# One transfer in place of two for the first pair of a middle quad, in a two-layer decoder with 32 experts

### What does this kernel compute?

```python
def expert_block(args):
    xb, e = args
    hu = xb @ w_in[e]                  # 1024 x 1024, 4 MB
    return (jax.nn.silu(hu[:, :EXPERT_FF]) * hu[:, EXPERT_FF:]) @ w_out[e]   # 512 x 1024, 2 MB
# N_GROUPS 4 x EXPERTS_PER_GROUP 8 = 32 experts in each of DEPTH = 2 layers, top 2 of one group for a token
```

### What does the change do?

In the middle quads pair 0 is loaded whole, by one transfer, after `up_done`, as the other three pairs are; TensorE waits for one semaphore of the pair instead of two. The count of loads on slot 1 follows.

```diff
-SPLIT_LOADS = QUADS - 3
...
-            return (2 if s < 2 else 1) + (1 + SPLIT_LOADS if s == 1 else 0 if s % 2 else QUADS) + 1
+            return (2 if s < 2 else 1) + (1 if s == 1 else 0 if s % 2 else QUADS) + 1
...
                         else:
-                            sp.wait_ge(rows_done, it * UN + (P0 + u))
                             if last_quad(it, u):
+                                sp.wait_ge(rows_done, it * UN + (P0 + u))
                                 load_last_up()
                                 load_last_down()
                                 continue
-                            load_pair(e0, 0, loaded[0], (0, KD // 2))
                             sp.wait_ge(up_done, it * (2 * UN) + 2 * (P0 + u))
-                            load_pair(e0, 0, loaded[1], (KD // 2, KD))
-                            for x in range(1, GRP):
+                            for x in range(GRP):
                                 load_pair(e0 + x, x, loaded[2 * x])
...
-                                else:
-                                    pe.wait_ge(loaded[1], it * (16 * UN) + 16 * ((loads(MIX1 + 1) if layer else 3) + u - 1))
                                 pairs_in()
```

### Where does the old version spend its time?

One profiled execution on the slowest core, in us unless ns is written; L12 is line 12 of the kernel. 1 busy time (PEld: TensorE's weight loads), 2 busy tenths in 40 slices (PEclk: granted clock), 3 DMA queues, 4 the chain that ended last, 5 costly groups with the idle time before them and its releaser, 6 DMA issues.

```text
span 1154.2 us, 12221 instructions
## 1 busy us (share of the span) xinstructions
PE 827.1 (72%) x5182; PEld 398.1 (34%) x5182; DVE 269.7 (23%) x497; ACT 147.0 (13%) x336; POOL 24.0 (2%) x27
## 2 busy tenths in 40 slices
PE   9999999673727282819789999968281919190968
PEld 8965655230303030303134565523030303030312
DVE  3565573010101010101038746301010101010101
ACT  2011212010101010101021251201010101010101
POOL 1000110000000000000002100000000000000000
PEclk9999999895959595959899999989595959595989
DMA  9994398999999999999999828899999999999997
GB/s 348 283 337 203 145 411 367 428 429 428 432 426 436 422 434 428 430 426 426 425 417 403 366 92 364 355 428 433 426 432 427 433 426 435 424 432 428 426 424 278
DMA packets 44105, 447.63 MB, mean 388 GB/s; under 512 B 3440, under 2 KB 5784, under 8 KB 23832
## 3 DMA queue, kind: packets, MB, share of 16 engines
q1 hardware_dynamic: 41984, 444.29, 91.9%
q10 hardware_dynamic: 2072, 2.62, 1.2%
HBM read 444.28 MB, written 2.62 MB: 387 GB/s over the span
## 4 chain that ended last, share of the span: by engine, by line
PE 49%; DMA 45%; SPq 4%; issue 1%; DVE 1%; ACT 1%; POOL 0%; POOLq 0%; DVEq 0%
PE ps L1412 47%; DMA ring<-in_moe_w_in 43%; SPq L473 3%; DMA spare<-in_moe_w_out 2%; SPq L385 1%; PE ps L1415 1%; ACT ps L678 0%; DVE work L1245 0%; ACT work L674 0%; DVE work L1240 0%; ACT work L645 0%; ACT work L781 0%; DVE work L839 0%; DVE ring L1293 0%; ACT work L769 0%
## 5 line engine op out<-in xcount | busy, mean ns | idle before, releaser
L1412 PE MATMUL ps<-ring,work 128*32 128x512 f32 (+1 forms) x2464 | 442.1, 655 | 289.8 <-DMA ring<-in_moe_w_in 278.2
L1412 PEld LDWEIGHTS ps<-ring,work 128*32 128x32 f32 (+1 forms) x2464 | 149.7, 133 | 560.4 <-issue 559.0
L1412 PE MATMUL ps<-work 128*32 128x512 f32 (+3 forms) x1170 | 209.7, 524 | 12.2 <-DVE work L1245 9.8
L1237 DVE SCALAR_TENSOR_TENSOR work<-work,ps 128x512 f32<-128x512 f32 x16 | 17.4, 1085 | 634.7 <-ACT work L704 634.7
L1412 PEld LDWEIGHTS ps<-work 128*32 128x32 f32 (+2 forms) x1170 | 87.7, 137 | 122.4 <-issue 108.5
L1412 PE MATMUL ps<-spare,work 128*32 128x512 f32 x256 | 113.8, 594 | 0.0
L704 ACT ACTIVATE work<-ps 128x512 f32<-128x512 f32 x16 | 17.5, 1095 | 538.6 <-PE ps L1412 538.6
L1412 PEld LDWEIGHTS ps<-work,xs 128*128 128x128 f32 x512 | 58.8, 192 | 15.1 <-issue 15.1
L1412 PE MATMUL ps<-work,xs 128*128 128x128 f32 x512 | 62.8, 279 | 0.0
L1412 PE MATMUL ps<-work,ring 128*128 128x128 f32 (+1 forms) x352 | 53.3, 313 | 0.3 <-DVE work L839 0.3
L1412 PEld LDWEIGHTS ps<-work,ring 128*128 128x128 f32 x352 | 49.3, 191 | 4.5 <-issue 0.6
(11 more groups left out here) (163 smaller groups left out, 367.2 us busy)
## 6 DMA issues: line engine op xcount, KB each, us to landing
ring<-in_moe_w_in SPq DMA_DIRECT2D x38, 4096.0 KB, 30.5
ring<-in_moe_w_in SPq DMA_DIRECT2D x50, 2048.0 KB, 15.1
work<-in_moe_w_out SPq DMA_DIRECT2D x42, 2048.0 KB, 34.6
spare<-in_moe_w_out SPq DMA_DIRECT2D x14, 2048.0 KB, 46.1
ring<-in_hg_w_in SPq DMA_DIRECT2D x7, 2048.0 KB, 21.5
work<-in_moe_w_out SPq DMA_DIRECT2D x6, 1024.0 KB, 32.8
ring<-in_w_kv SPq DMA_DIRECT2D x3, 2048.0 KB, 27.9
work<-in_moe_w_out SPq DMA_DIRECT2D x9, 512.0 KB, 29.0
```

The source lines that it names most:

```text
L1237: dve.scalar_tensor_tensor(hid_rows, hid_rows, 1.0, in_hidden(6), ALU.add, ALU.mult).then_inc(silu_ready, 1)
L1412: return pe.matmul(o, l, r, start=start, stop=stop)
```

### How long did it take before?

| | |
|---|---|
| median of 3 runs | 1159.47 us (1158.52 to 1159.68) |
| profiled execution | 1156.08 us, its span 1154.2 us |
| TensorE busy | 827.1 us (72%), granted clock 0.868 on average |
| the weight queue q1 | 444.29 MB, 41984 packets, 91.9% of 16 engines' span |
| read from HBM | 444.28 MB; 387 GB/s over the span |
| chain that ended last | TensorE 49%, DMA 45%, SyncE's issues 4% |

### Did it help?

The kernel now needs 0.60% more time.

The kernel after takes 1165.08 us (median of 6 runs, 1160.97 to 1165.31) beside 1158.60 us for the kernel before (6 runs, 1156.87 to 1159.68). The ratio is 1.0060, interval 1.0046 to 1.0073: slower by some 6.5 us, and just above the range that was forecast. The two profiled executions, 1156.08 us before and 1165.31 us after, lie further apart than the medians, so sizes read from this pair of traces are on the large side.

What follows compares the result with a forecast made beforehand. The prediction took the weight stream as the bound; a loss of 0 to 0.2 us a quad, up to 2 us in ten quads, likeliest 0.5 us, led to 1160.0 us, range 1156.5 to 1165.0.

Steps and rivals of the forecast that it cites:

- the kernel is bound by the weight stream where the change acts: Middle quads: TensorE waits 39.71 us for four pairs and works 16.83 us, while the DMA share stays 0.98 to 1.01.
- the rows of 32 KB neither gain nor lose anything that matters: Pair 0's load: rates with 16 KB and 32 KB rows not usefully distinguishable, 418 GB/s in the first half against 426 around it.
- the queue would still hold some 0.8 us of stream when the next transfer's data began: After up_done at 847.20: second matrices last to about 849.7, new data from about 848.9, some 0.8 us to spare on average.
- The price of 0 to 0.2 us a quad: Middle quads: only DMA engines ahead of the rest idle, up to 2 us in ten quads, likeliest 0.5 us.
- The first-byte time of about 1.4 us: Start of the late transfer: a 256 KB store lands after 2.0 us, 0.6 us of it moving, hence 1.4 us.
- The strongest way to the other side: Engines finish unevenly, 4 MB transfer starts about 1.2 us later: 0.4 us or more a quad, about 1164 us; slower 0.30.

### Why was the prediction wrong?

The main cause: the early half of the first pair was what the weight queue lived on while TensorE finished a quad, and the change took it away. With it the 16 DMA engines still had about 6.3 us to move when the rest of the pairs was issued, after TensorE's last read of the pairs (layer 1, by the landing on the median engine); without it they had 1.06 us on average, 0.18 us in the worst quad. Around the ten issues they then idled 6.2 us, and their first packets took 5.5 us longer than packets of that size do elsewhere (mean of the engines, sums over the ten middle quads), where the kernel before has 0.2 and 0.2 us. The ten quads' pairs landed 7.2 us later on the last engine in the profiled pair, and the time rose from 1158.60 to 1165.08 us.

- **That the kernel is bound by the weight stream where the change acts:** right. TensorE was busy while the stream fell to 82 GB/s, and its work on the pairs was not longer (80.95 us after, 82.57 before, over the middle quads of layer 1); the waits for the pairs grew, from 203.38 to 206.02 us.
- **That the rows of 32 KB neither gain nor lose anything that matters:** borne out. With both halves, in rows of 16 KB, issued late, the kernel still took 1163.93 us (1.0049, 1.0029 to 1.0070). A row of 32 KB took about 1.22 us in the steady stream, two of 16 KB 1.23 us, in both kernels. With a quarter early and rows of 24 KB in the rest, the pairs landed as in the kernel before (0.0 us late on the mean engine). The intervals of the run with both halves late and of the change (1.0046 to 1.0073) leave room for a smaller share of the row length, which is not settled.
- **That the queue would still hold some 0.8 us of stream when the next transfer's data began:** this is the step that failed. The end of the second matrices was reckoned as 849.7 us, from the landing of the pairs that TensorE saw. That is right for the last engine, whose semaphore update came at 849.60. But the others are ahead: in the kernel before, the data of the last second matrix ended at 847.22 us on the first engine, 847.67 on the median and 849.16 on the last, with the issue at 847.20. So the median engine had 0.5 us left at the issue, not 2.5, and a first packet 0.97 us after the issue comes 0.5 us too late for it. The spread between the engines was 1.9 us in that quad, and in the profiled run of the change it reached 3.1 us: there one engine landed its share at 797.11 us, the median at 794.29, and the issue came at 795.01, after most had run dry.
- **The price of 0 to 0.2 us a quad:** over three times too small even at its upper end. The change lost 0.65 us a quad by the times (6.5 us over ten) and 0.72 us on the last engine of the profiled pair. Only idling had been priced. Besides it, the first packets of a transfer that starts right after its issue are slow, which no term of the sum had.
- **The first-byte time of about 1.4 us, counted from the end of the issuing instruction:** too long, and on the safe side. It was taken from a store's 2.0 us to landing. The first packet of a pair began 0.96 to 1.0 us after the start of the issuing instruction where engines were free, so it was not a late start of the transfer that broke the sum. The Trainium skill, in "DMA: Bandwidth & Descriptors", section "Latency and other measured facts", gives about 600 ns to the first byte of a transfer issued on this path. This trace agrees if it is counted from the end of the issuing instruction: 0.97 us less 0.33 us is 0.64 us.
- **The strongest way to the other side:** it named uneven engines together with a start of the transfer some 1.2 us later than estimated, 0.4 us or more a quad and 1164 us. The uneven engines were there, and the trace of the kernel before already has them; the late start was not (0.64 us against the 1.4 estimated). That 1164 us came so near the measured time is in part luck: its late start did not come, and slow first packets, which it did not name, added time in its place.

The lead (what the engines still have to move at the issue) and the form of the transfer were tested apart. With a quarter of the pair early in place of a half the kernel took 1.0003 times the time of before (0.9989 to 1.0016), with an eighth 1.0008 (0.9994 to 1.0023). With the change as it is, but 20 small products that nothing uses on TensorE ahead of the fourth pair, so that its granted clock rose (1.00 over the work on the pairs in two quads of layer 1, where the change had 0.84 to 0.90) and the issue came sooner, it took 1.0036 (1.0022 to 1.0050), while 42 such products in the kernel before gave 1.0009 (0.9998 to 1.0019). In order of what the engines had left at the issue:

| kernel | left at the issue, us | idle, us | slow packets, us | pairs late, mean and last engine, us | ratio |
|---|---|---|---|---|---|
| the change | 1.06 | 6.2 | 5.5 | 9.2, 7.2 | 1.0060 |
| both halves of the pair after the last read | 1.2 | 4.5 | 4.1 | 7.3, 6.2 | 1.0049 |
| the change, 42 small products | 1.55 | 2.7 | 4.5 | 5.0, 3.4 | 1.0057 |
| the change, 20 small products | 1.89 | 2.6 | 3.6 | 4.2, 2.2 | 1.0036 |
| an eighth early | 2.60 | 0.7 | 2.2 | 2.1, 0.5 | 1.0008 |
| a quarter early | 4.25 | 0.1 | 0.2 | 0.0, 0.2 | 1.0003 |

Idle, slow packets (what the packets after the issue took beyond the usual time of their size) and lateness (of the landing of each quad's last pair, against the kernel before) are sums over the ten quads from one profiled execution each. That of the run with 42 products was its fastest (1160.51 us, median 1162.44), which may be why its sums look better than its ratio.

### What carries over to other kernels?

When transfers follow a wait on compute, count what the queue still holds at that moment for the engine that is furthest ahead, not from the landing that the consumer saw, which is the last engine's; here 2.6 us of queued work on the mean engine left the time within its noise (1.0008, 0.9994 to 1.0023), and 4.25 us left next to no idle time either. An early part need not be large: 1 MB, a quarter of the pair, served as well as 2 MB. The Trainium skill, in "DMA: Bandwidth & Descriptors", section "Rules for kernel authors", says to issue a DMA early, compute, and wait on its semaphore late, so that the fixed setup cost overlaps. The runs with an eighth and a quarter of the pair issued early agree: with 2.60 and 4.25 us still queued, the start of the next transfer was covered.

### What did the hardware show beyond that?

- Packets were slow when they started soon after their issue. In the profiled run of the change, all 44 packets of 32 KB that began within 1.1 us of the quad's first issue took long, 1.95 us on average; of those that began 1.1 to 1.5 us after it all 55, with 1.78 us; from 3 us on the mean was 1.22 to 1.26 us. The runs with 42 and 20 small products give the same steps (1.95 and 2.00 us, 1.85 and 1.74 us, then 1.22 to 1.24 us). Why they are slow is not shown.
- The 16 engines of one queue drifted apart and stayed apart while the stream did not stop: in the kernel before, the landing of one transfer spread over 2.0 to 2.1 us from 204 to 477 us and over 1.7 to 2.0 us from 749 to 1042 us. Twice the spread grew, without a pause in the stream as a whole: to 3.1 us at 482 us and to 3.3 us at 1052 us. What set that off is not shown.
- A stretch in which the queue has run empty brought them together again: in the run of the change the spread went from 3.1 to 1.2 us across that at 795 us, and from 2.4 to 1.3 us across that at 972.5 us. So across the one at 795 us the mean engine fell back by 1.9 us against the kernel before, but the last engine, for which TensorE waits, by only 0.4 us.
